# An early load of h, the last squares of a norm on TensorE, and two interleaved up-projection chunks

## The edit

The load of h is issued by SyncE at a new step "hl" at the first scores of the last pair, ahead of the loads that follow there, instead of behind all of mixer A's loads. In the three later norms VectorE adds up only the first seven squares, and TensorE accumulates that sum and the last squares with two matmuls against ones. In FFN 0 the first two chunks of the up-projection are made together, k by k, and the filling matmuls between the k of the first chunk are gone.

```diff
--- before.py
+++ after.py
@@ -104,7 +104,7 @@
 
 IDLE_FIRST, IDLE_TILE = 16, 6
 IDLE_START = 16
-IDLE_SUM, IDLE_NORM, IDLE_ROW, IDLE_HEADS = 10, 18, 2, 8
+IDLE_SUM, IDLE_NORM, IDLE_HEADS = 10, 18, 8
 
 
 
@@ -378,6 +378,7 @@
         for n in range(10):
             if n == 0:
                 order.append(("sx",) + tile(p, 0))
+                order.append(("hl",))
             order.extend(turn(p, n - 2))
             order.extend(scores_over(p, n - 1))
             order.extend(scores_both(p, n))
@@ -595,15 +596,15 @@
         def norm_square(act, z, k):
             z.h_ready(act, k)
             if k == 0 and z.no > 2:
-                act.wait_ge(n_add, 7 * (z.no - 2))
+                act.wait_ge(n_mm, z.no - 2)
             if k > 2:
-                act.wait_ge(n_add, 7 * (z.no - 2) + k - 2)
+                act.wait_ge(n_add, 6 * (z.no - 2) + k - 2)
             act.activation(z.sq[k % 2] if k else z.sum, z.of(k), ACT.Square).then_inc(n_sq, 1)
 
         def norm_sum(v, z, k):
             v.wait_ge(n_sq, KC * z.no + k + 1)
             if k > 1:
-                v.wait_ge(n_add, 7 * (z.no - 2) + k - 1)
+                v.wait_ge(n_add, 6 * (z.no - 2) + k - 1)
             v.tensor_tensor(z.sum, z.sum, z.sq[k % 2], ALU.add).then_inc(n_add, 1)
 
         def start_square(act, z, k):
@@ -656,11 +657,14 @@
                 pe.matmul(ps[:, bank, 0:2 * P], blk, head_ops[:].rearrange("p a n -> p (a n)"), start=True, stop=True)
 
         def norm_mm(pe, z):
-            pe.wait_ge(n_add, 7 * (z.no - 1))
+            pe.wait_ge(n_add, 6 * (z.no - 1))
             nb = z.banks[1]
+            w = z.n // nb
             for t in range(nb):
-                w = z.n // nb
-                mm = pe.matmul(norm_parts(z)[:, t, :], ones, z.sum[:, w * t:w * t + w], start=True, stop=True)
+                pe.matmul(norm_parts(z)[:, t, :], ones, z.sum[:, w * t:w * t + w], start=True, stop=False)
+            pe.wait_ge(n_sq, KC * (z.no + 1))
+            for t in range(nb):
+                mm = pe.matmul(norm_parts(z)[:, t, :], ones, z.sq[(KC - 1) % 2][:, w * t:w * t + w], start=False, stop=True)
             mm.then_inc(n_mm, 1)
 
         def norm_rsqrt(act, z):
@@ -831,7 +835,7 @@
         s1_ready, aux_done, rot_read, ln_done, r_ready, s1_sum, roped = [
             sem(f"qk_{x}") for x in ("s1", "aux", "rot_read", "ln", "r", "sum", "roped")]
         k_stored = [sem(f"k_stored{i}") for i in range(2)]
-        vs_out, v_stored = sem("vs_out"), sem("v_stored")
+        vs_out, v_stored, h_in = sem("vs_out"), sem("v_stored"), sem("h_in")
         ck_in, cv_in, ck_turned, ck_out = [sem(f"cached_{x}") for x in ("k_in", "v_in", "turned", "out")]
         scored_x, scored, masked_x, masked, exped, den_step, scaled, turned = [
             sem(f"a_{x}") for x in ("scored_x", "scored", "masked_x", "masked", "exped", "den", "scaled", "turned")]
@@ -1318,6 +1322,9 @@
                     else:
                         sp.wait_ge(n_lo, 2 * KC)
                     cached_keys_sp(sp, p, 0, ck_raw, ck_in)
+                elif kind == "hl":
+                    sp.wait_ge(roped, NPIECE * PAIRS)
+                    sp.dma_start(columns(arena[:, 0:KC * NQ], NQ), a["x_own"]).then_inc(h_in, 16)
                 elif kind == "cvl":
                     if p:
                         sp.wait_ge(pv_done, 4 * p)
@@ -1368,7 +1375,7 @@
         late_in = sem("late_in")
         tails = tails.rearrange("p (l t c) -> p l t c", l=2, t=3)
         st_sum = st_sum.rearrange("p (l c) -> p l c", l=2)
-        h_in, h_added, aout_full, down_full = sem("h_in"), sem("h_added"), sem("aout_full"), sem("down_full")
+        h_added, aout_full, down_full = sem("h_added"), sem("aout_full"), sem("down_full")
         conv_first, conv_step, conv_done, e_ready, f_raw, f_hi_ready, f_lo_ready = [
             sem(f"ffn_{x}") for x in ("first", "step", "conv", "e", "raw", "hi", "lo")]
         st_step, tail_out, y_out = sem("st_step"), sem("tail_out"), sem("y_out")
@@ -1419,10 +1426,8 @@
                 landed[0] += 1
 
         def after_a_sp(sp):
-            sp.wait_ge(roped, NPIECE * PAIRS)
             for parity in range(2):
                 sp.wait_ge(k_stored[parity], 16 * NG * PAIRS // 2)
-            sp.dma_start(h, a["x_own"]).then_inc(h_in, 16)
             sp.wait_ge(o_lo_ready, PAIRS)
             sp.wait_ge(v_stored, 32 * PAIRS // BLOCK_PAIRS)
             for to, of in ((live, a["consts"][:, C_LIVE:C_BCOS]), (cw, a["conv_w"]), (st, a["state"])):
@@ -1452,7 +1457,7 @@
 
         def sum_behind(v, z, n):
 
-            if z is not None and n > 0:
+            if z is not None and 0 < n < KC - 1:
                 norm_sum(v, z, n)
 
         def aout_dve(v):
@@ -1466,7 +1471,6 @@
                 sum_behind(v, F0.norm, n - 1)
                 if n % 2:
                     split_lo_to(v, U_FFN0 + n // 2)
-            sum_behind(v, F0.norm, KC - 1)
 
         def aout_act(act):
 
@@ -1483,12 +1487,20 @@
                 pe.wait_ge(conv_done, i - 3)
             w = w_parts(u, P)
             for k in range(KC):
-                if i == 0:
-                    if k:
-                        keep_clock(pe, BO, IDLE_ROW)
-                    wait_normed(pe, z.norm, k)
                 mm = product(pe, ps[:, i % 4, 0:z.n], [x[:, k, :] for x in w], [x[:, k, :] for x in z.x], k == 0, k == KC - 1)
             mm.then_inc(w_used, 1)
+
+        def first_two_up_pe(pe, z):
+
+            for i in range(2):
+                wait_w(pe, z.unit + i)
+            for k in range(KC):
+                wait_normed(pe, z.norm, k)
+                for i in range(2):
+                    mm = product(pe, ps[:, i, 0:z.n], [x[:, k, :] for x in w_parts(z.unit + i, P)],
+                                 [x[:, k, :] for x in z.x], k == 0, k == KC - 1)
+                    if k == KC - 1:
+                        mm.then_inc(w_used, 1)
 
         def late_up_pe(pe, z, i):
 
@@ -1506,7 +1518,9 @@
             keep_clock(pe, BO, IDLE_SUM)
             norm_mm(pe, z.norm)
             keep_clock(pe, BO, IDLE_NORM)
-            for i in range(2 * FC):
+            if z.l == 0:
+                first_two_up_pe(pe, z)
+            for i in range(0 if z.l else 2, 2 * FC):
                 if z.l:
                     late_up_pe(pe, z, i)
                 else:
@@ -1597,7 +1611,6 @@
                     wait_down(v, z, n)
                     add_h(v, n, 4 + n % 4, NQ - z.m, z.m)
                     sum_behind(v, following, n - 1)
-            sum_behind(v, following, KC - 1)
 
         def first_tap_act(act, z, i):
 
@@ -2012,7 +2025,6 @@
                 wait_w_used(v, U_BOUT + n)
                 add_h(v, n, n % 4, NQ - NH, NH)
                 sum_behind(v, F1.norm, n - 1)
-            sum_behind(v, F1.norm, KC - 1)
 
         def bout_act(act):
             for n in range(KC):
```

## The program it belongs to

```python
def rms_norm(x, g):
    xf = x.astype(jnp.float32)
    y = xf * lax.rsqrt(jnp.mean(xf * xf, axis=-1, keepdims=True) + EPS)
    return (y * g.astype(jnp.float32)).astype(x.dtype)

def conv_ffn(hn, conv_state, w_up, conv_w, conv_b, w_down):
    T = hn.shape[1]
    u = hn @ w_up
    uc = jnp.concatenate([conv_state.astype(u.dtype), u], axis=1)
    c = sum((conv_w[j] * uc[:, j:j + T] for j in range(CONV_W)), conv_b)
    gate, val = jnp.split(c, 2, axis=-1)
    return (jax.nn.silu(gate) * val) @ w_down, uc[:, T:]

h = x
for layer in range(DEPTH):
    hn = rms_norm(h, attn_norm_g[layer])
    ...                                  # mixer A or B gives mix
    h = h + mix
    f, ncs = conv_ffn(rms_norm(h, ffn_norm_g[layer]), cs, ...)
    h = h + f
```

## Baseline

| what | value |
|---|---|
| time, median of 3 runs | 910.03 us (907.27 to 913.94) |
| the profiled execution | 911.39 us, its span 909.6 us on core 5 |
| spans of the eight cores | 892.0 to 909.6 us |
| granted TensorE clock, core 5 | 0.955 of full |
| TensorE matmuls, VectorE, ScalarE, GpSimd busy | 95%, 48%, 44%, 14% |
| chain of waits, by engine | PE 86%, ACT 4%, DVE 3%, DMA 3%, issue 2%, POOL 1% |
| matmul with ones, second later norm (L663) | 683.57 us, 0.70 us |
| filling matmuls behind it (L656 x18) | 684.38 us, 2.15 us |
| last addition of squares, norm of FFN 1 (L607) | 785.65 us, 0.29 us |
| matmul with ones, norm of FFN 1 (L663) | 786.00 us, 0.49 us |

### Profiler output for the unedited kernel

One profiled execution on the slowest core, in us unless ns is written; L12 is line 12 of the kernel. 1 busy time (PEld: TensorE's weight loads), 2 busy tenths in 40 slices (PEclk: granted clock), 3 DMA queues, 4 the chain that ended last, 5 costly groups with the idle time before them and its releaser, 6 DMA issues.

```text
span 909.6 us, 18387 instructions; the slowest of 8 cores (892.0 to 909.6 us)
## 1 busy us (share of the span) xinstructions
PE 863.1 (95%) x7369; PEld 807.7 (89%) x7369; DVE 437.1 (48%) x1109; ACT 399.1 (44%) x973; POOL 124.8 (14%) x103
## 2 busy tenths in 40 slices
PE   6789999999999999998877999999999899999998
PEld 5679999988988999987677999999999667999998
DVE  0580054564555102555446888887535645344410
ACT  4530254565566114663435666665424533233300
POOL 1430244232244104320020000000000000000000
PEclk9889999999999999999778999999999858999999
DMA  8440274242344305320064556657639910698820
GB/s 240 126 140 2 66 211 120 86 125 57 93 125 117 90 1 152 111 65 15 2 181 146 157 176 182 186 183 230 190 116 268 320 67 3 224 300 288 292 90 15
DMA packets 41342, 126.39 MB, mean 139 GB/s; under 512 B 5495, under 2 KB 12945, under 8 KB 39754
## 3 DMA queue, kind: packets, MB, share of 16 engines
q1 hardware_dynamic: 39050, 112.51, 40.5%
q10 hardware_dynamic: 2112, 12.19, 4.8%
q0 software_dynamic: 96, 0.52, 0.4%
HBM read 121.16 MB, written 15.69 MB: 150 GB/s over the span
## 4 chain that ended last, share of the span: by engine, by line
PE 86%; ACT 4%; DVE 3%; DMA 3%; issue 2%; POOL 1%; ACTq 0%; SPq 0%; DVEq 0%
PE ps L575 16%; PE ps L576 16%; PE ps L577 15%; PE ps L1502 9%; PE ps L1029 5%; PE ps L1526 4%; DMA w_raw<-in_weights 2%; PE ps L1127 2%; PE ps L1803 2%; PE ps L2007 2%; PE ps L1770 2%; PE ps L1071 2%; PE ps L656 2%; PE ps L1075 2%; PE ps L1099 2%
## 5 line engine op out<-in xcount | busy, mean ns | idle before, releaser
L575 PE MATMUL ps<-xh,w_hi 128*128 128x260 f32 (+3 forms) x720 | 212.4, 295 | 2.3 <-ACT arena L1164 2.3
L576 PE MATMUL ps<-xl,w_hi 128*128 128x260 f32 (+3 forms) x720 | 204.5, 284 | 0.0
L577 PE MATMUL ps<-xh,w_lo 128*128 128x260 f32 (+3 forms) x720 | 204.2, 284 | 0.0
L575 PEld LDWEIGHTS ps<-xh,w_hi 128*128 128x128 f32 x720 | 136.5, 190 | 4.7 <-ACT arena L1164 3.4
L576 PEld LDWEIGHTS ps<-xl,w_hi 128*128 128x128 f32 x720 | 136.6, 190 | 1.0
L577 PEld LDWEIGHTS ps<-xh,w_lo 128*128 128x128 f32 x720 | 136.5, 190 | 0.0
L570 POOL TENSOR_TENSOR w_lo<-w_raw,w_hi 128x1024 fp32r<-128x1024 f32 x25 | 62.6, 2508 | 177.8 <-ACT w_hi L566 177.8
L566 ACT CAST w_hi<-w_raw 128x1024 fp32r<-128x1024 f32 x61 | 63.3, 1042 | 27.1 <-DMA w_raw<-in_weights 17.3
L576 PE MATMUL ps<-xl,w_more 128*128 128x260 f32 (+1 forms) x224 | 63.5, 283 | 0.0
L575 PE MATMUL ps<-xh,w_more 128*128 128x260 f32 (+1 forms) x224 | 63.4, 283 | 0.0
L577 PE MATMUL ps<-xh,w_more 128*128 128x260 f32 (+1 forms) x224 | 63.3, 282 | 0.0
(11 more groups left out here) (201 smaller groups left out, 1932.7 us busy)
## 6 DMA issues: line engine op xcount, KB each, us to landing
w_raw<-in_weights SPq DMA_DIRECT2D x75, 512.0 KB, 4.3
late_f<-in_weights SPq DMA_DIRECT2D x64, 512.0 KB, 5.1
arena<-in_weights SPq DMA_DIRECT2D x51, 512.0 KB, 4.0
out_cache<-in_cache ACTq DMA_DIRECT2D x23, 356.0 KB, 4.1
arena<-in_x SPq DMA_DIRECT2D x8, 256.0 KB, 13.2
out_v_a<-arena SPq DMA_DIRECT2D x2, 1024.0 KB
out_cache<-in_cache ACTq DMA_DIRECT2D x7, 292.0 KB, 3.6
arena<-in_cache SPq DMA_DIRECT2D x24, 64.0 KB, 2.9
```

The lines of the kernel that those rows point to most:

```text
L575: pe.matmul(out, w[0], x[0], start=first, stop=False)
L576: pe.matmul(out, w[0], x[1], start=False, stop=False)
L577: return pe.matmul(out, w[1], x[0], start=False, stop=last)
```

## Measured

The edit hardly moved the run time (-0.42%).

Over 20 runs each the median of the changed kernel was 908.34 us (905.34 to 910.97) and that of the kernel before 913.14 us (907.27 to 1010.69), 4.80 us apart. The ratio is taken over fast runs alone, so without the one of 1010.69 us: it is 0.9958, 95% interval 0.9940 to 0.9976, that is 3.8 us less (2.2 to 5.5). On a second chip the same pair gave 0.9953 (0.9919 to 0.9986). The 910.03 us that the prediction started from was the median of three runs; the 20 runs put the kernel before 3.1 us higher.

A forecast was written before the change was run, and what follows sets the result against it. TensorE was taken to bound the kernel (95% busy) except at norm waits. 4.5 us (3.6 at low clock) before FFN 0's third chunk, 0.7 at later norms and about 0.1 for h gave 4.4 to 5.3: 910.0 to 905 us, range 900.5 to 909.5.

The forecast's parts named there:

- The main cause of the gain: Between mixer A and FFN 0: first two up-projection chunks end near 492.3 instead of 494.0 and 496.8 us, 4.5 us gained.
- The start of the sum: Whole kernel: the time before the change was taken as 910.0 us, from which 905 us was expected.
- The early load of h: Projection after mixer A: TensorE does not stall for h, its second chunk ending at 469.80 us; worth about 0.1 us.
- The last squares on TensorE: FFN 0's norm: sums end at 482.8 to 483.8 us, not 485.62; VectorE's other work limits the scaling's gain to 1.8 us.
- The two chunks together: FFN 0's up-projection: after the last low part near 491.5 us, 6 matmuls of 0.12 us end both chunks near 492.3.
- The prediction's other case: FFN 0's norm: with a low clock, 18 filling matmuls take 3.64 us, holding the product until 487.4; gain 3.6 us.
- The later norms: Two later norms: an addition of 0.3 to 0.4 us leaves each path, partly replaced by a matmul; 0.7 us together.

## Looking back

### Why the prediction was right about the main mechanism and too low in the time

The change was forecast to save 4.4 to 5.3 us, giving 905 us from 910.0. It saved 3.8 us (2.2 to 5.5) by the ratio of the runs, 4.80 us by their medians, and the kernel took 908.34 us. Two terms of the sum failed: the level that it started from, and the gain at the two later norms.

**The main cause of the gain** is the stretch between mixer A and FFN 0's third up chunk: from the end of mixer A to that chunk it fell from 34.19 to 29.64 us, the mean of eight cores, 4.55 us. The forecast for it was 4.5 us. FFN 1's norm gave 0.19 us, and the other stages between mixer A and the last up chunk of FFN 1, mixer B apart, kept their length to 0.01 us. Together 4.74 us, inside the measured interval. That 913.14 less 4.74 meets the median so closely is luck: the interval is 3.3 us wide.

**The start of the sum failed.** The prediction took the median of three runs, 910.03 us, as the level of the kernel before. Over 20 runs it was 913.14 us. This makes 3.1 of the 3.3 us between 905 and 908.34: measured from 913.14, a time of 905 would have been a saving of 8.1 us, more than twice the 3.8 us of the ratio. The saving of 5 us that 905 stood for was a little more than the stages show. The three runs reached from 907 to 914 us, which is more than the whole effect.

**The early load of h: forecast 0.1 us, since TensorE's second chunk ends only just before the load does.** That the 7 us DMA on the chain of waits is worth far less than 7 us was right. But the 0.1 us was read on core 5 alone. From the end of TensorE's second chunk to the second addition to h, the kernel before waited 0.12 us on that core, up to 0.82 us on others and 0.29 us in the mean; with the early load it is 0.04 us on all cores. The second addition moved by 0.27 us in the two profiles and by 0.23 us with the load moved alone, as this 0.25 us says. Where the load lands later it counts for more: with the two chunks made together as the only change, the wait was 1.00 us in the mean and 2.44 us on one core.

**The last squares on TensorE: forecast 1.8 us at FFN 0's norm.** Right, with its limit, that VectorE still splits a weight and makes its state sums: the scaling starts 1.73 us earlier, and the last state sum ends 0.04 us ahead of it. With the last squares moved to TensorE alone it was 1.74 us there and 1.85 us at the third chunk.

**The two chunks together: forecast that both end soon behind the last low part.** Right: from the last low part to the third chunk's copy it takes 4.00 us instead of 6.55 us. With the two chunks made together as the only change the gain there was 1.64 us. On four cores of that run a stretch at 0.81 of the clock took part of it; on the four others it was 1.9 us, because the 18 filling matmuls, at 1.2 GHz after the long wait, let TensorE start 0.28 to 1.07 us after its first operand, and two chunks leave no room to catch up. With the two chunks undone and the rest kept, the stretch was 6.72 us (6.47 to 6.53 us on the six cores with a steady clock). The prediction's other case was that this low clock holds the product back, for 3.6 us instead of 4.5. The norm's two first matmuls were indeed at 1.2 GHz (1.20 us on core 5, where the two ahead of mixer B took 0.60 us at full clock), but the clock rose among the fillers behind them, at 481.64; they ended at 483.0, as the first low part came.

**The later norms: forecast 0.7 us, measured 0.19 us.** This term was wrong, and the step that failed was that an addition leaves the path and the matmul in its place mostly fits under the wait. Ahead of mixer B nothing is gained: ScalarE loads the table for the Ln, 1.28 us, behind the last square, and the Ln starts as the load ends (2.19 us after the last addition in both kernels). The trace of the kernel before shows this load, from 683.07 to 684.35, and the sum left it out. With the table loaded early and 4 fillers fewer the gain was only 0.20 us, since the sum of the first seven squares ends 0.1 us before the last square, and two matmuls in a row take the place of one addition and one matmul. At FFN 1's norm the 0.19 us hold at full clock; with 0.81 of the clock granted there it is 1.88 us with the new norm against 1.90 us with the old.

**At the same clock nothing is given back in mixer B.** The two profiles seem to say otherwise, 93.35 against 96.19 us. With the last squares alone on TensorE the stage took 91.98 us. Single cores lie between 86.69 us, with no time at 1.2 GHz, and 103.08 us, with 41 us of it; two cores reach 104.2 and 104.4 us with 70 us at 0.81 and 24 us at 1.2 GHz. Cores that were equally long at 1.2 GHz take the same time with either norm: 93.28 and 93.20 us at 17.1 us, 100.34 and 100.32 us at 34.1 us. What stays open is whether the change makes the low clock last longer. The mean time at 1.2 GHz was 18.2 us over the 24 cores profiled with the old norm and 20.1 us over the 40 with the new, with a scatter of 10 us by core. By the 0.41 us that each us at 1.2 GHz costs here, that is 0.8 us of mixer B, with a standard error of 1 us: an estimate that does not tell from none. Why the clock falls on one core and not on another in the same code stays open.

### What to carry to other kernels

Before adding up what a change saves, look at how far the runs of the kernel before lie apart: with three runs over 7 us and an effect of 5 us, the ratio can be forecast but the time cannot. Count stages on every core from a common event; that showed 0.2 us where the spans of the cores differ by up to 17.6 us. Read a wait on all cores before it is priced: core 5 had 0.12 us where another had 0.82 us. And for each wait that is shortened name what ends second: here it was VectorE's other work at one norm and a table load at the next.

### What the runs showed of the hardware

On the two further chips, where the parts of the change were measured one by one, the granted clock had a third level. Two cores of the kernel with only the load of h moved, core 1 and then core 2, in FFN 0 (columns: stretch, us, busy time and instructions of TensorE, its weight loads, VectorE, ScalarE and GpSimd, then the granted clock, the DMA share and GB/s):

```profile
500.00:560.00 60.00, 60.00 (x499) 60.00 (x498) 50.50 (x103) 39.36 (x84) 0.00 (x0) 1.00 0.60 178
...
500.00:560.00 60.00, 60.00 (x452) 60.00 (x451) 45.11 (x92) 35.40 (x76) 0.00 (x0) 0.81 0.48 154
```

In this stretch cores 2, 3, 6 and 7 were at 0.81 and cores 0, 1, 4 and 5 at 1.00: neighbouring cores shared the level. Later in the same run, in FFN 1, cores 0 to 5 stood at 0.81 from the first copy of an up chunk to the last and took 93.14 us for it, where a core at full clock takes 77.40 us. The Trainium skill, TensorE: Matmul & The Clock Gate, part on the HAM clock gate, tells of a peak-current limiter that takes a whole die to 13/16 of the clock, 0.8125; the level agrees with the 0.81 here, but in this stretch the trace shows a pair of cores of each die at it, and not a whole die.

In mixer B the time goes by how long TensorE is granted 1.2 GHz. Over 64 cores of eight profiles each us at 1.2 GHz lengthened the stage by 0.41 us and each us at 0.81 by 0.12 us, from 86.2 us at full clock. This is a fit to these traces, with a residual of 0.35 us.
